# GpSimd's low part of a weight piece: four subtractions of 512 columns in place of one of 2048

### What is the reference?

```python
def reference(x, ...):
    h = x
    for layer in range(2):
        u = rms_norm(h, norm_mix[layer])
        if layer == 0:
            mix = hybrid_mixer(u, ...)      # u @ w_in, RG-LRU, latent attention, concat @ w_out
        else:
            mix = nsa_mixer(u, ...)         # u @ w_in, three branches of attention, @ w_out
        h = h + mix
        h = h + squared_relu_mlp(rms_norm(h, norm_mlp[layer]), mlp_w1[layer], mlp_w2[layer])
    return h
```

### Which lines change?

The one subtraction of a piece becomes four, each of 512 columns (HALF is 512), and the last one alone raises `ready`. The helper runs 27 times in the program: 19 times written out and 8 times within a loop of two rounds. The first piece, the first piece of layer 0's output projection (line 1388) and the second one, whose low part VectorE makes (line 3013) have code of their own that stays.

```diff
             def split_low(t, p):
 
                 k = p % 4
                 pool.wait_ge(split_hi, t * 4 + (p + 4))
-                nc.gpsimd.tensor_tensor(W_lo[:, k, :], W_raw[:, k, :], W_hi[:, k, :].bitcast(F32), ALU.subtract
-                                        ).then_inc(ready, 1)
+                for j in range(4):
+                    x = slice(j * HALF, (j + 1) * HALF)
+                    last = nc.gpsimd.tensor_tensor(W_lo[:, k, x], W_raw[:, k, x], W_hi[:, k, x].bitcast(F32), ALU.subtract)
+                last.then_inc(ready, 1)
```

### What does the profiler show before the change?

The page is one execution under the profiler, slowest core; times in us unless marked ns, Lnnn a source line. Parts: engine busy times, 40 slices in busy tenths (PEclk is TensorE's granted clock), DMA queues, the critical chain, the costliest instruction groups (busy, mean ns, idle before and its releaser), DMA issues. The chain is left out here.

```text
span 2703.0 us, 38062 instructions
## 1 busy us (share of the span) xinstructions
PE 2552.9 (94%) x14128; PEld 2072.4 (77%) x14128; DVE 1814.8 (67%) x2858; ACT 1133.4 (42%) x2191; POOL 1137.8 (42%) x810
## 2 busy tenths in 40 slices
PE   8999899979998899999988899999998999989999
PEld 5777667868887778877877788888786788767787
DVE  6644754567776999873049766666554777779993
ACT  4526543143334343322135666666424333434331
POOL 5342665224443444432127444445620545334441
PEclk8999999999999999999988999999999999999999
DMA  4010003213343544221333413112221334264441
GB/s 163 32 47 32 1 1 117 86 63 145 156 154 120 196 150 145 105 109 48 99 92 82 129 52 103 52 52 52 106 75 70 121 152 161 85 222 152 149 144 63
DMA packets 87518, 275.77 MB, mean 102 GB/s; under 512 B 9495, under 2 KB 38551, under 8 KB 72679
## 3 DMA queue, kind: packets, MB, share of 16 engines
q1 hardware_dynamic: 83784, 255.17, 27.6%
q10 hardware_dynamic: 3552, 18.18, 1.7%
HBM read 197.50 MB, written 73.86 MB: 100 GB/s over the span
## 5 line engine op out<-in xcount | busy, mean ns | idle before, releaser
L1531 PE MATMUL ps<-U_hi,RH 128*128 128x512 f32 x912 | 356.6, 391 | 12.2 <-DVE H L878 7.5
L1535 PE MATMUL ps<-U_lo,RH 128*128 128x512 f32 x912 | 355.2, 389 | 0.0
L1536 PE MATMUL ps<-U_hi,RL 128*128 128x512 f32 x912 | 355.0, 389 | 0.0
L1006 POOL TENSOR_TENSOR RL<-RAW,RH 128x512 fp32r<-128x512 f32 x112 | 159.5, 1424 | 446.1 <-ACT RH L727 446.1
L727 ACT ACTIVATE RH<-RAW 128x512 fp32r<-128x512 f32 x280 | 175.6, 628 | 305.9 <-PE ps L1536 300.7
L1531 PE MATMUL ps<-U_hi,W_hi 128*128 128x512 f32 (+2 forms) x656 | 264.9, 404 | 35.9 <-ACT PH L704 18.7
L1531 PE MATMUL ps<-SH,RH 128*128 128x512 f32 x656 | 259.1, 395 | 38.1 <-DVE H L876 18.7
L1482 POOL TENSOR_SCALAR PX<-PX,rinv,GATE 128x640 f32<-128x640 f32 (+7 forms) x256 | 197.8, 784 | 206.6 <-DVE rinv L3250 206.6
L1535 PE MATMUL ps<-U_lo,W_hi 128*128 128x512 f32 (+2 forms) x656 | 260.6, 397 | 0.0
L1536 PE MATMUL ps<-U_hi,W_lo 128*128 128x512 f32 (+2 forms) x656 | 260.4, 397 | 0.0
L1535 PE MATMUL ps<-SL,RH 128*128 128x512 f32 x656 | 257.9, 393 | 0.0
(11 more groups left out here) (382 smaller groups left out, 6036.8 us busy)
## 6 DMA issues: line engine op xcount, KB each, us to landing
hid_d<-HO SPq DMA_DIRECT2D x24, 1792.0 KB, 5.7
W_raw<-in_pieces SPq DMA_DIRECT2D x30, 1024.0 KB, 5.2
RAW<-in_pieces SPq DMA_DIRECT2D x28, 1024.0 KB, 4.8
RAW<-in_pieces SPq DMA_DIRECT2D x56, 512.0 KB, 7.7
RHA<-hid_d SPq DMA_DIRECT2D x12, 1024.0 KB, 5.1
RHB<-hid_d SPq DMA_DIRECT2D x12, 768.0 KB, 6.7
U_rawh<-hid_d SPq DMA_DIRECT2D x12, 768.0 KB, 4.6
U_raw<-hid_d SPq DMA_DIRECT2D x12, 768.0 KB, 6.9
```

The source lines that it names most:

```text
L1006: G_.tensor_tensor(ring(RL[i], n), quarter(n, (B22, B11)[i - 5]), ring(RH[i], n).bitcast(F32), ALU.subtract).then_inc(u_lop.sem, 1)
L1531: m = mm(o, a_hi, b_hi, start=first, stop=False, skip_group_check=again)
L1535: mm(o, a_hi, b_lo, start=False, stop=False, skip_group_check=again)
L1536: return mm(o, a_lo, b_hi, start=False, stop=last, skip_group_check=again)
```

### How long did it take before?

| What | Value |
|---|---|
| Median of three runs | 2705.32 us (2703.23 to 2710.79) |
| The profiled execution's own time | 2704.78 us |
| Its span | 2703.0 us |
| TensorE (PE) busy | 2552.9 us, 94% of the span |
| VectorE (DVE) busy | 1814.8 us, 67% |
| GpSimd (POOL) busy | 1137.8 us, 42% |
| Line 1300, GpSimd's cast of a piece, 28 times | 54.9 us, mean 1961 ns |
| The chain that ended last: PE; DVE; POOL | 37%; 7%; 1% of the span |
| Start of layer 0's output projection on PE | 434.74 us |

### What happened to the run time?

The kernel needs nearly the same time, 0.40% less.

The kernel after takes 2695.3 us in the median of 13 runs (2690.7 to 2704.1), against 2706.85 us for the kernel before in 13 runs (2699.59 to 2712.56). The ratio is 0.9960 with a 95% interval of 0.9948 to 0.9973: 10.8 us less, between 7.3 and 14.1 (the two medians lie 11.6 us apart). The profiled execution took 2696.7 us, with a span of 2694.9 us against 2703.0.

A forecast was written before the change was run, and what follows sets the result against it. TensorE, busy for 94% of the span, was taken to bound the kernel. Added costs of 0 to 1.5 us on the path gave 2705.3 + 0.7 = 2706 us, with a range of 2701 to 2712 us.

The forecast's parts named there:

- TensorE bounds the kernel and never waits for a piece as such: Where the change acts, TensorE is busy for 94% of the span; pieces are ready before they are wanted.
- The change takes nothing away: Over the 27 pieces, the change only adds fixed costs, 0 to 1.5 us of them on the path.
- The added time on GpSimd: Over 27 pieces, 0.53 to 0.8 us more each, 14 to 22 us more of GpSimd's time in all.
- the 0.53 us more of the estimate: For one piece on GpSimd, four operations take 5052 ns against 4520 ns for the fastest whole one.
- The second attention: Two subtractions stand between scalings of probabilities there; a delay of under 1 us could show once or twice.
- Pieces three and four of layer 0's output projection: The tightest place seen: delays of 0.8 and 1.6 us fit into slacks of about 9 and 13 us.
- The strongest way to a slower end: Shorter operations meet VectorE worse, over 2 us for each of 27 pieces, some 10 us reaching TensorE: 2716 us.
- the 512-column operations of the first 16 us: GpSimd operations at the start, median 1721 ns, cited as short operations meeting VectorE's work worse.

### Why was the prediction wrong?

The prediction was 2706 us with a range of 2701 to 2712 and 0.05 for faster by over 0.3%; the kernel took 2695.3 us, 0.40% less by the ratio.

The main cause of the measured time: GpSimd's long subtraction held VectorE. In the kernel before, a VectorE addition of squares with both inputs in SBUF took up to 4.25 us in place of 0.69, since it started inside a subtraction of 2048 columns and could only run once that had ended. In layer 1's input norm TensorE then waited 2.4 us and then ran at the lower clock for some 7 us (0.50 of full speed). In the norms of the two MLPs it waited 1.7 and 1.6 us for a VectorE addition that stood behind the held one. With four parts the addition takes 1.72 us at most, TensorE waits 1.1 us in layer 1's input norm, the clock stays up, and that stretch of 36.3 us takes 31.8; the waits at the MLPs are gone, and each of their stretches is 1.8 to 1.9 us shorter. Cutting only the pieces split at that norm, the first two of layer 1's input projection (and the two that share their code), already gave 5.1 us (1.1 to 8.9) of the 10.8; with the first two pieces of each MLP added it was 7.8 us (5.1 to 10.6). The MLPs' pieces alone gave 2.2 us (4.9 less to 0.8 more), which is not separated from nothing: behind their norms 2.4 and 0.8 us were lost again to a lower clock.

Step by step:

- TensorE bounds the kernel and never waits for a piece as such: this held. Its list of waits after has again no line for GpSimd's subtraction.
- "The change takes nothing away": this is the step that failed, as it put the relief of VectorE at nothing. It looked at the engine that the diff touches and at who waits for it by semaphore. A hold of VectorE by GpSimd has no semaphore: the list of waits shows it only as a wait of TensorE for VectorE (2.4 us for the sum of squares, 3.2 us for additions to the running sum H), never for GpSimd. It shows in the busy time of the engine held: VectorE's was 1814.8 us and fell to 1790.4 with not one instruction changed. The same form of operation taking 684 ns at least and 4249 ns at most, in the kernel before, was the sign to look for.
- The added time on GpSimd was put at 14 to 22 us and came to 28.2. A piece alone takes 5.03 us in place of 4.61, a little under the 0.53 us more of the estimate; beside VectorE it takes up to 6.3 us in the norms and 9.8 us in the recurrence, since VectorE now gets in between the parts.
- The second attention was named as the one place where the added time could reach TensorE, by under 1 us once or twice: this held. There two subtractions stand ahead of scalings of probabilities that TensorE waits for, and its two waits grew from 0.27 and 1.03 us to 0.71 and 1.45, 0.9 us in all. With two parts they were 0.39 and 1.18 us, and with these two left whole and the eight at the norms in four parts 0.27 and 1.03 again.
- Pieces three and four of layer 0's output projection were said to be ready 9 and 13 us before they are wanted: this held, as TensorE ran through that projection without a wait for a piece.
- The strongest way to a slower end had the contact between the two engines in it, and the wrong way round. It took the 512-column operations of the first 16 us, with a median of 1721 ns, as a sign that short operations meet VectorE worse. For GpSimd each of them is longer, but what counts is the other side: VectorE, which stands ahead of TensorE, is held for a shorter time.

What is not settled. Cutting only the 19 pieces split away from these norms gave 4.6 us (1.1 to 8.4), of which a trace shows 0.5 us, in the recurrence. The traces also show falls of the clock that come or go with the same idle time before them: near 1225 us TensorE idles 2.32 us in each kernel, and the clock falls behind it in five of the seven profiled executions, at a cost of 1.6 us. Near 370 us the lower clock lasts twice as long in the profiled execution of before as in that of after, and near 435 us it is there in before and not in after, at the same idle time; the two make 3.1 of the 8.1 us between the two spans. The largest such step is near 1510 us: four of the seven executions lose 4.2 us there at the same idle time (4.83 us in the 30 us of before), the other three, those of before and after among them, do not. Single executions can't put these down to the change. No run left the subtraction whole and moved it away from a norm, which would show the hold by another way than smaller parts.

### What carries over to other kernels?

When a helper engine runs long elementwise operations beside VectorE, look at the spread of one form of VectorE operation: a maximum that reaches the end of the other engine's operation is a hold, whatever the list of waits says. Cutting the long operation bounds the hold. It costs the helper a few tenths of a microsecond undisturbed (0.42 us here) and more where the other engine gets in between (5.43 us became 9.84 for one piece), so look also for waits behind the helper. It pays where the operation held stands close ahead of TensorE; half the length already shortened the three stretches at the norms as much as a quarter did, though the total times can't tell the two apart. Expect the clock to give or take as much as the idle time itself: count a gain only over many runs.

### What did the runs show of the hardware?

- GpSimd's subtraction of 2048 columns (4.93 us there, 4.61 undisturbed) holds a VectorE addition of 512 columns with two SBUF inputs until it ends (4.24 us in place of 0.69), while one with an input in PSUM runs beside it in 0.67 us. GpSimd's cast does the same: an addition that began at 1167.31 us, inside a cast that ended at 1168.28, took 1.52 us.
- A small VectorE multiplication with one SBUF tensor as input is held too. In the kernel before, one of 128x128 elements that began 0.12 us into a subtraction of 4.66 us ended with it, after 4626 ns in place of 282 in the median; with four parts the longest took 1916 ns. This is that line in before:

```profile
L2642 DVE TENSOR_SCALAR ndh<-cs,rsd x24: 274/282/4626, 486.7 to 2039.0; 128x128 f32<-128x128 f32 x24
```

- Between two parts of a subtraction VectorE gets its turn. Four parts took 5.03 us undisturbed, and 5.82 us with three additions of squares let in; in those four parts no addition took more than 1.62 us.
- A wait of 2.96 to 2.98 us at the same place of the program left TensorE's clock at its upper level in one kernel and was followed by 5 us at the lower level (0.50) in another. Idle time alone, at this length, doesn't tell whether the clock falls.
